# Between the layers of the second block: eight X chunks first, their low halves after, the first two tiles of the next product side by side, and its root in four columns

### Which function is being tuned?

```python
for i in range(4):
    h = rmsnorm_2(x, pre_norm[i])          # root of the mean square of x, per token
    y = layer[i](h)                        # begins with h @ w_in, ends with ... @ w_out
    x = x + rmsnorm_2(y, post_norm[i])     # the norm of y goes into x
def rmsnorm_2(x, g):
    return x * lax.rsqrt(jnp.mean(x * x, axis=-1, keepdims=True) + EPS) * g
```

### What was edited?

For the three norms between layers of the second block, VectorE forms all eight chunks of X first, with two PSUM banks for the scaled y, and the eight low halves afterwards. The weights of the second tile are split ahead of the norm. TensorE makes two passes over the chunks: in the first WH x UH and WL x UH of tile 0 and the chunk's part of the sum of squares, in the second WH x UL of tile 0 and, two chunks behind, all three products of tile 1. The sum of squares goes into four columns (tokens on partitions), so that the root and the reciprocal are 128x4; TensorE spreads the result over the partitions and VectorE copies it to R.

```diff
+    def tensor_pair(self, e):
+        ...
+        for n in range(2):
+            e.wait_ge(m.acc_free[self.bank(n)], self.free(0, n))
+        e.wait_ge(m.high_ready.sem, self.u0 + 1)
+        for c in range(DC):
+            e.wait_ge(m.x_high.sem, root.renorm.h0 + c + 1)
+            product(0, 0, 0, c)
+            if c == 0:
+                e.wait_ge(m.low_ready.sem, self.u0 + 1 + RAW_SLOTS)
+            product(0, 1, 0, c)
+            root.tensor_chunk(e, c)
+        for c in range(DC):
+            e.wait_ge(m.splits.sem, self.rhs_ready + c + 1)
+            mm = product(0, 0, 1, c, last=(c == DC - 1))
+            if c == DC - 1:
+                mm.then_inc(m.unit_done.sem, 1)
+            if c == root.INVERTED + 1:
+                root.tensor_spread(e)
+            if c >= lag:
+                second(c - lag)
+        for c in range(DC - lag, DC):
+            mm = second(c)
+        mm.then_inc(m.unit_done.sem, 1)
...
 class Renorm(Step):
...
+        if self.following is not None:
+            self.next_gemm.high(e, 0, 1)
...
+        def scaled(c):
+
+            if c > 1:
+                e.wait_ge(m.x_new.sem, self.x0 + c - 1)
+            e.scalar_tensor_tensor(m.ps[:, 2 + c % 2, :], self.y[:, c, :], self.gain(c), self.R, ALU.mult, ALU.mult).then_inc(*v.next())
+
+        if self.following is not None:
+            e.wait_ge(*v.last)
+            scaled(0)
+            for c in range(DC):
+                made = v.sem, v.n
+                if c < DC - 1:
+                    scaled(c + 1)
+                x = m.X[:, c, :]
+                e.wait_ge(*made)
+                e.tensor_tensor(x, x, m.ps[:, 2 + c % 2, :], ALU.add).then_inc(*v.gives(m.x_new.sem, self.x0 + c + 1))
+            for c in range(DC):
+                low(c)
+                if c == self.following.INVERTED:
+                    self.following.invert(e)
+            e.memset(m.SS[:], 0.0).then_inc(*v.next())
...
+class PairRoot(LateColumnRoot):
+    chunks = DC
+    pairs = True
+    INVERTED = 4
+
+    def tensor_spread(self, e):
+        m = self.m
+        e.wait_ge(m.inverse.sem, self.i0 + 1)
+        for t in range(TT):
+            ins = e.transpose(m.ps[:, 6, t * P:(t + 1) * P], m.RI[:, t:t + 1].to_broadcast([P, P]), m.IDENT[:])
+        ins.then_inc(m.spread.sem, 1)
+
+    def invert(self, e):
+        m = self.m
+        e.wait_ge(m.root.sem, self.rb + 1)
+        e.reciprocal(m.RI[:], m.RS[:]).then_inc(m.inverse.sem, 1)
+
+    def vector(self, e):
+        m, v = self.m, self.m.vec
+        e.wait_ge(m.spread.sem, self.p0 + 1)
+        e.tensor_copy(m.R[:], m.ps[:, 6, :]).then_inc(*v.next())
+        e.wait_ge(*v.last)
...
-            m.chunk_root = ChunkRoot(m, st) if next_gain is not None else None
+            m.chunk_root = None
+            if next_gain is not None:
+                m.chunk_root = ChunkRoot(m, st) if y is None else PairRoot(m, st)
+                st.following = m.chunk_root if y is not None else None
```

More of the change, by code:

```diff
@@ L221, in __init__ @@
         self.q0 = m.squares.reserve(iters * squares)
+        self.paired = root is not None and root.pairs
+        if self.paired:
+            root.renorm.next_gemm = self
     def unit(self, i, j):
@@ L299, in scalar @@
                 for x in range(len(t.units)):
-                    if (n == 0 or not ahead) and (self.iters > 1 or self.u0 + j + x + 1 < len(m.unit_k)):
+                    if (n == 0 and not self.paired or not ahead) and (self.iters > 1 or self.u0 + j + x + 1 < len(m.unit_k)):
                         self.high(e, i, j + x + 1)
@@ L319, in tensor @@
             for t, n, j, a in self.walk():
+                if self.paired and n < 2:
+                    if n == 1:
+                        self.tensor_pair(e)
+                    continue
                 root = self.root if n == 0 else None
@@ L360, in tensor, with product, second @@
                 self.tensor_tail(e, i, n)
+    def tensor_pair(self, e):
+        m, root = self.m, self.root
+        lag = 2
+        slot = lambda n: (self.u0 + n) % SPLIT_SLOTS
+        out = lambda n: m.ps[0:self.body[n].cols, self.bank(n), :]
+        def product(n, w, x, c, last=False):
+            H, L = self.body[n].rhs
+            weights = (m.WH, m.WL)[w][:, slot(n), c, 0:self.body[n].cols]
+            return e.matmul(out(n), weights, (H, L)[x][:, c, :], start=(c == 0 and w == x == 0), stop=last)
+        def second(c):
+            if c == 0:
+                e.wait_ge(m.high_ready.sem, self.u0 + 2)
+            product(1, 0, 0, c)
+            product(1, 0, 1, c)
+            if c == 0:
+                e.wait_ge(m.low_ready.sem, self.u0 + 2 + RAW_SLOTS)
+            return product(1, 1, 0, c, last=(c == DC - 1))
+        for n in range(2):
[4 more added lines that the diff above has]
+            product(0, 0, 0, c)
+            if c == 0:
+                e.wait_ge(m.low_ready.sem, self.u0 + 1 + RAW_SLOTS)
[13 more added lines that the diff above has]
+        mm.then_inc(m.unit_done.sem, 1)
+        for n in range(2):
+            self.tensor_mid(e, 0, n)
+            self.tensor_tail(e, 0, n)
     def vector(self, e):
@@ L478 @@
     chunks = 0
+    pairs = False
     def __init__(self, m, n, need=None, dest=None):
@@ L825, in __init__ @@
         self.u0 = m.square_used.reserve(DC - 1 if n else 0)
+        self.following = self.next_gemm = None
     def squared(self, c):
@@ L856, in low @@
                                    ALU.mult, ALU.subtract).then_inc(*v.gives(m.splits.sem, self.s0 + c + 1))
+        def scaled(c):
[18 more added lines that the diff above has]
+            e.wait_ge(*v.last)
+            return
         for c in range(DC):
```

### Where does the old version spend its time?

The page is one execution under the profiler, slowest core; times in us unless marked ns, Lnnn a source line. Parts: engine busy times, 40 slices in busy tenths (PEclk is TensorE's granted clock), DMA queues, the critical chain, the costliest instruction groups (busy, mean ns, idle before and its releaser), DMA issues.

```text
span 3401.4 us, 44063 instructions
## 1 busy us (share of the span) xinstructions
PE 3301.1 (97%) x16322; PEld 2611.0 (77%) x16322; DVE 1848.6 (54%) x2928; ACT 1113.3 (33%) x1836; POOL 1385.9 (41%) x691
## 2 busy tenths in 40 slices
PE   9999999999999999999999999999999999999998
PEld 7888877778888788887777888887776666777676
DVE  5532378875433464234888643335545648575753
ACT  4222234422222422223443222223234642344332
POOL 4444454444444344444544444443242223322342
PEclk9999999999999999999999999999999989999999
DMA  5333332244433334333313443344642222322221
GB/s 147 93 116 92 106 88 66 60 122 135 131 89 110 102 120 146 88 102 95 81 44 101 127 133 91 94 155 124 212 131 60 59 57 68 60 46 69 84 86 50
DMA packets 632956, 335.01 MB, mean 98 GB/s; under 512 B 97774, under 2 KB 622703, under 8 KB 631247
## 3 DMA queue, kind: packets, MB, share of 16 engines
q1 hardware_dynamic: 608062, 286.80, 30.4%
q10 hardware_dynamic: 23680, 44.32, 3.6%
q0 software_dynamic: 1040, 1.57, 0.1%
HBM read 308.65 MB, written 23.98 MB: 98 GB/s over the span
## 4 chain that ended last, share of the span: by engine, by line
PE 83%; DVE 11%; issue 3%; ACT 2%; POOL 0%; DVEq 0%; DMA 0%; ACTq 0%; POOLq 0%
PE ps L345 25%; PE ps L334 25%; PE ps L346 24%; PE ps L1138 2%; PE ps L1172 1%; PE ps L1162 1%; DVE UH L440 1%; PE ps L520 1%; DVE TURN L449 1%; DVE UL L443 1%; DVE ps L864 1%; DVE UL L855 0%; DVE SS L452 0%; DVE PRE L385 0%; PE ps L1289 0%
## 5 line engine op out<-in xcount | busy, mean ns | idle before, releaser
L270 POOL TENSOR_TENSOR WL<-RAW,WH 128x1024 fp32r<-128x1024 f32 (+4 forms) x606 | 1297.3, 2142 | 1977.3 <-ACT WH L292 1976.7
L345 PE MATMUL ps<-UH,WH 128*128 128x512 f32 x3056 | 1218.5, 399 | 48.1 <-DVE UL L855 16.4
L346 PE MATMUL ps<-UL,WH 128*128 128x512 f32 x3056 | 1195.8, 391 | 0.0
L292 ACT ACTIVATE WH<-RAW 128x1024 fp32r<-128x1024 f32 (+4 forms) x605 | 571.0, 945 | 1170.6 <-PE ps L334 1126.7
L334 PE MATMUL ps<-UH,WL 128*128 128x512 f32 x3056 | 802.7, 394 | 0.7 <-POOL WL L270 0.7
L345 PEld LDWEIGHTS ps<-UH,WH 128*128 128x128 f32 x3056 | 574.5, 188 | 206.5 <-issue 43.9
L334 PEld LDWEIGHTS ps<-UH,WL 128*128 128x128 f32 x3056 | 570.0, 187 | 132.9 <-issue 12.5
L346 PEld LDWEIGHTS ps<-UL,WH 128*128 128x128 f32 x3056 | 574.8, 188 | 121.4 <-issue 4.5
L345 PE MATMUL ps<-HH,WH 128*128 128x512 f32 x704 | 273.9, 389 | 0.0
L346 PE MATMUL ps<-HL,WH 128*128 128x512 f32 x704 | 273.9, 389 | 0.0
L385 DVE TENSOR_TENSOR PRE<-ps,R 128x512 f32<-128x512 f32 x144 | 99.4, 691 | 293.1 <-PE ps L334 289.4
(11 more groups left out here) (447 smaller groups left out, 3441.1 us busy)
## 6 DMA issues: line engine op xcount, KB each, us to landing
RAW<-w_ff_in SPq DMA_DIRECT2D x176, 512.0 KB, 3.8
RAW<-w_in SPq DMA_DIRECT2D x72, 512.0 KB, 3.9
RAW<-w_ff_out SPq DMA_DIRECT2D x64, 384.0 KB, 3.4
RAW<-w_ff_out SPq DMA_DIRECT2D x64, 320.0 KB, 3.1
RAW<-d_w_in SPq DMA_DIRECT2D x24, 512.0 KB, 3.8
CM<-cm_dram ACTq DMA_DIRECT2D x8, 1088.0 KB, 10.5
RAW<-b_w_in SPq DMA_DIRECT2D x17, 512.0 KB, 3.7
RAW<-w_out SPq DMA_DIRECT2D x16, 512.0 KB, 3.8
```

What stands on the lines that cost most here:

```text
L270: e.tensor_tensor(m.WL[:, s, 0:k, :], m.RAW[:, r, 0:k, :], m.WH[:, s, 0:k, :].bitcast(F32), ALU.subtract).then_inc(m.low_ready.sem, 1)
L292: e.activation(m.WH[:, s, 0:k, :], m.RAW[:, r, 0:k, :], ACT.Copy).then_inc(m.high_ready.sem, 1)
L345: e.matmul(out, m.WH[:, s, c, 0:t.cols], H[:, k0 + c, :], start=(x == 0 and c == 0), stop=False)
L346: e.matmul(out, m.WH[:, s, c, 0:t.cols], L[:, k0 + c, :], start=False, stop=False)
```

### What were the times without the change?

| what | value |
|---|---|
| time, median of 3 runs (lowest to highest) | 3404.64 us (3404.55 to 3409.43) |
| span of the profiled execution | 3401.4 us |
| busy share of the span | PE 97%, DVE 54%, POOL 41%, ACT 33% |
| chain that ended last | PE 83%, DVE 11%, issue 3%, ACT 2% |
| granted TensorE clock, 2553 to 2580 us (into sliding-window attention) | 1.00 |
| the same, 2796 to 2823 us (into latent attention) | 0.87 |
| the same, 3154 to 3181 us (into the gated unit) | 0.81 |

### What did the forecast say?

VectorE was taken to bound the norms, with TensorE waiting for each low half; savings of 3.5 + 2.5 + 2.5 = 8.5 us over three norms gave 3396.2 us, between 3392.5 and 3401.5 us.

### Faster or slower?

The edit cost 0.71% of the run time.

The change made the kernel slower: 3428.70 us (3427.70 to 3429.95) against 3404.68 us, a ratio of 1.0071 (95% interval 1.0058 to 1.0083), 24 us more where 8.5 us less were forecast.

A forecast was written before the change was run, and what follows sets the result against it.

The forecast's parts named there:

- VectorE set the pace with 2.2 us a chunk: Norms before the change: X takes 0.76 + 0.69 us, its low half 0.75 us, eight times; TensorE idles between chunks.
- forming X first would bring a chunk every 1.5 us: First pass at full clock: with X alone on VectorE, the eighth chunk comes after 12.0 us.
- the 24 matmuls of tile 1 would go into idle time: Tile 1, alone on TensorE before: 5.4 us of matmuls move into TensorE's idle time.
- a norm would fall from 25.8 to 22.3 us at full clock: First scaling to start of tile 2: 3.5 us less for one norm at full clock.
- the columns keep up at full clock: First pass, per chunk: two matmuls 0.45 us and columns 0.81 us on TensorE, under X's 1.5 us.
- a backlog forms at their start. I take 1 us off each: Two norms with clocks 0.87 and 0.81: half-rate chunks need about 2.5 us, so each gains 2.5 us, not 3.5.
- The other side: First pass at 1.2 GHz in all three norms: 20 us instead of 12, 3420 us; slower by over 0.2%: chance 0.04.

### Why was the prediction wrong?

**The main cause of the loss is the granted clock of TensorE during the sum of squares in columns.** With the change, TensorE went through the first pass over the chunks at 1.2 GHz, in the second and third norm all the way and in the first from the third chunk on: in the second norm, from 2819 to 2831 us, it was busy 12.00 of 12.00 us at a clock of 0.50. Four one-column products of a chunk then take 1.70 us (0.95 us at full clock), a chunk 2.56 us (1.35 us at full clock, in the first norm), and X, which came every 1.38 us, was complete 12.5 us before the first pass was (2818.5 and 2831.03 us, second norm). With the same order but the old full-width sum (a 128x512 product with ones per chunk) the clock was back at the third chunk, a chunk took 1.33 us, and the kernel took 3397.2 us instead of 3428.7 us. With the columns alone in the old order it took 3428.1 us. So the order alone gains about 8 us, the columns alone lose about 23 us, and the two do not add up: beside the columns the order gains nothing (3428.7 us against 3428.1 us), as X, which it brings earlier, only waits for TensorE.

**Right: what bounds the norm, and what the new order gives.** The prediction said that VectorE set the pace with 2.2 us a chunk, that forming X first would bring a chunk every 1.5 us (1.38 us measured), that the 24 matmuls of tile 1 would go into idle time, and that a norm would fall from 25.8 to 22.3 us at full clock, or to 23.3 us where the clock is low at its start. In the new order with the full-width sum the three norms took 21.7, 23.0 and 23.1 us. The forecast that the columns keep up at full clock, too, fits the 1.35 us.

**Wrong: the step "a backlog forms at their start. I take 1 us off each", for the two norms that begin at a low clock.** It took the low clock for a matter of the first chunks, as in the kernel before, and priced the columns at 0.81 us from a norm at full clock, where six 512-wide products stood beside each four columns (2300 to 2313 us of the kernel before). But the change takes out what had raised the clock in these norms, the wide product with ones: with it the clock was back at the third chunk, and with columns in its place it stayed low even in the old order, where the low-half products remained in the loop. In the changed kernel the clock did not come back until the second pass, and in the first norm, which began at full clock and was priced without any loss, it fell during the pass. The three norms lost 5.8, 7.5 and 7.8 us against before, 21.1 us in all, instead of gaining 8.5 us.

**The other side was named, with too small a chance.** "TensorE stays at 1.2 GHz through the whole first pass in all three norms" was given as the strongest way to a slower kernel, at 3420 us, and slower had a chance of 0.04. It is what happened, but for the first two chunks of the first norm. The size was short by 9 us, since about half of the second pass runs slow too (it took 9.87 us in the second norm, where 7.25 us and 0.8 us for the spreading had been forecast), and because of 2.5 us of waiting behind the third norm, told in the last section.

**How the columns do it.** In these norms they neither raised the clock nor kept it from rising. With the sum of squares left out altogether the clock stayed at 0.50 through the first pass of the second norm all the same (3400.8 us), and with eight 384-column matmuls more per chunk, columns in place, it came back in the second chunk there, and a chunk less its extra matmuls took 1.36 us. One such matmul more per chunk did not bring it back, and made the kernel 8.4 us slower than the change (3437.1 us). So two things came together for the loss: nothing in the pass brought the clock back, and the columns were enough work that a half-rate TensorE fell behind X. Without the columns TensorE was at half rate too, and kept up.

The Trainium skill, "TensorE: Matmul & The Clock Gate", section "What's actually happening", says that the gate is set by how busy TensorE has been recently. This case's trace differs if busy is read from the profile: TensorE was busy the whole stretch from 2819 to 2831 us, and the clock was 0.50. The measurement decides: the profile's busy share did not tell the clock here.

### What carries over to other kernels?

A narrow matmul that looks cheap in a dense stretch can be dear elsewhere: before replacing a wide product by columns, look at what else TensorE does in that stretch, because the wide product may be what keeps the clock up. Price TensorE's work at 1.2 GHz as well wherever it waits for another engine, and ask at which of the two prices it still keeps pace. When a change bundles a new order with a new form of an operation, time each alone and both together: here the order gained about 8 us alone, the columns lost about 23 us alone, and in the new order they lost 31.5 us (3428.7 less 3397.2), since the gain went too.

### What did the runs show of the hardware that was not expected?

Work on TensorE can be free: in the new order, doing the sum of squares full width gave 3397.2 us, and leaving it out gave 3400.8 us. The ratios to the kernel before overlap (0.9969 to 0.9989 and 0.9975 to 0.9994), and the three norms took 67.8 us with it and 67.2 us without, so neither is shown to be faster. Likewise 168 extra matmuls in the three norms (eight a chunk instead of one) cost nothing, 3437.0 us against 3437.1 us.

The 2.5 us that came behind the third norm were met in the new order with the full-width sum as well, so they belong to the order. Timeline of the kernel after, GpSimd, VectorE and TensorE behind the third norm:

```profile
3207.48 1.20 POOL L2382 DMA_DIRECT2D WSG<-d_w_s  x1
...
3208.12 5.05 DVE L503 TENSOR_TENSOR TURN<-VF 128x512 f32<-128x512 f32 x1
...
3210.23 2.38 POOL L273 TENSOR_TENSOR WL<-RAW,WH 128x1024 fp32r<-128x1024 f32 x1
...
3214.55 0.79 PE L352 MATMUL ps<-UH,WH 128*128 128x512 f32 x1 [3.16 <-DVE PRE L439]
...
3215.14 0.63 PE L353 MATMUL ps<-UL,WH 128*128 128x512 f32 x1
```

A square that took VectorE 0.69 us before (at 3184.62 us) now falls on GpSimd's DMA issues and its next weight split and takes 5.05 us. Tile 1 leaves PSUM later, TensorE waits 3.16 us, and it starts again at half rate. The Trainium skill, "Trainium Architecture — The Big Picture", section "What this means for kernel authors", says that VectorE and GpSimd share a pair of SBUF ports under an exclusive lock. The trace fits it, with 5.05 us against 0.69 us: the square ends 0.56 us after the weight split does. Which of GpSimd's instructions it waited for is open, since in the kernel before the same square ran beside the last of these DMA issues (at 3184.63 us) and still took 0.69 us. No run here took the overlap away alone, so for this square it is argued, not shown.
